# Decode attention with whole key pages, one-map-per-bank scores and indirect value loads; expert weights requested after the last value product

**Profile.** One profiled execution on the slowest core, in us unless ns is written; L12 is line 12 of the kernel. 1 busy time (PEld: TensorE's weight loads), 2 busy tenths in 40 slices (PEclk: granted clock), 3 DMA queues, 4 the chain that ended last, 5 costly groups with the idle time before them and its releaser, 6 DMA issues.

```text
span 711.7 us, 11555 instructions
## 1 busy us (share of the span) xinstructions
PE 598.0 (84%) x4204; PEld 382.5 (54%) x4204; DVE 276.2 (39%) x606; ACT 137.6 (19%) x292; POOL 121.9 (17%) x220
## 2 busy tenths in 40 slices
PE   6999999988995667799997969899898777778674
PEld 5777676455673454465554626566566444444331
DVE  1561269137456682552666551101111000000257
ACT  2000641143334140010100111111111111111122
POOL 6000000012107364330101002112121111111000
PEclk9999999998999598799999789999999999999987
DMA  9430303149009999990079997999999999999582
GB/s 257 169 119 0 119 0 117 46 160 282 3 1 289 309 298 336 295 286 3 10 297 421 422 386 291 417 414 415 416 416 416 415 416 416 416 417 405 208 304 103
DMA packets 58163, 186.99 MB, mean 263 GB/s; under 512 B 11667, under 2 KB 15763, under 8 KB 49410
## 3 DMA queue, kind: packets, MB, share of 16 engines
q1 hardware_dynamic: 44608, 151.96, 56.9%
q0 software_dynamic: 11328, 29.01, 12.2%
q10 hardware_dynamic: 2178, 5.38, 1.9%
HBM read 176.80 MB, written 18.42 MB: 274 GB/s over the span
## 4 chain that ended last, share of the span: by engine, by line
PE 54%; SPq 20%; DMA 10%; DVE 8%; issue 4%; ACT 3%; POOL 0%; POOLq 0%; DVEq 0%; ACTq 0%
PE ps L791 12%; SPq L433 7%; PE ps L987 7%; SPq L436 7%; PE ps L1128 6%; SPq L432 4%; PE ps L840 4%; PE ps L805 4%; DMA arena<-in_w_down_e_dram 4%; PE ps L1151 3%; DMA arena<-in_cache_k_dram 2%; PE ps L928 2%; DVE arena L1610 2%; PE ps L962 2%; ACT arena L1279 1%
## 5 line engine op out<-in xcount | busy, mean ns | idle before, releaser
L1128 PE MATMUL ps<-arena 128*64 128x256 f32 x1088 | 125.3, 387 | 17.9 <-DMA arena<-in_w_up_e_dram 17.1
L1128 PEld LDWEIGHTS ps<-arena 128*64 128x64 f32 x1088 | 89.6, 140 | 58.4 <-DMA arena<-in_w_up_e_dram 16.9
L1849 DVE TENSOR_TENSOR arena<-ps,arena 128x128 f32<-128x128 f32 x34 | 9.9, 291 | 206.4 <-ACT arena L1380 206.4
L791 PE MATMUL ps<-arena 128*128 128x288 f32 x352 | 85.9, 407 | 0.1
L1151 PE MATMUL ps<-arena 128*64 128x512 f32 x272 | 62.1, 597 | 23.1 <-DMA arena<-in_w_down_e_dram 10.9
L791 PEld LDWEIGHTS ps<-arena 128*128 128x128 f32 x352 | 66.8, 190 | 18.8 <-issue 0.5
L987 PE MATMUL ps<-arena 128*128 128x512 f32 x128 | 58.3, 601 | 0.0
L1151 PEld LDWEIGHTS ps<-arena 128*64 128x64 f32 x272 | 21.5, 136 | 52.8 <-issue 52.8
L691 POOL DMA_INDIRECT y_rows<-arena x17 | 17.2, 1012 | 173.9 <-ACT arena L1387 157.4
L576 POOL DMA_DIRECT2D arena<-in_cache_v_dram x64 | 34.9, 545 | 70.5 <-PE ps L964 35.7
L1610 DVE STREAM_TRANSPOSE arena<-arena 128x512 f32<-128x512 f32 x64 | 40.3, 680 | 12.6 <-DMA arena<-in_cache_k_dram 12.3
(11 more groups left out here) (341 smaller groups left out, 750.2 us busy)
## 6 DMA issues: line engine op xcount, KB each, us to landing
arena<-in_w_gate_e_dram SPq DMA_DIRECT2D x34, 1024.0 KB, 15.4
arena<-in_w_up_e_dram SPq DMA_DIRECT2D x34, 1024.0 KB, 23.8
arena<-in_w_down_e_dram SPq DMA_DIRECT2D x34, 1024.0 KB, 25.1
arena<-in_cache_k_dram SPq DMA_DIRECT2D x128, 128.0 KB, 4.9
arena<-in_cache_v_dram POOLq DMA_DIRECT2D x64, 256.0 KB, 7.1
arena<-in_w_in_dram SPq DMA_DIRECT2D x4, 2048.0 KB, 8.1
arena<-in_w_out_dram SPq DMA_DIRECT2D x2, 2048.0 KB, 16.5
x_rows<-arena ACTq DMA_DIRECT2D x8, 512.0 KB, 10.0
```

The lines of the kernel that those rows point to most:

```text
L791: last = mm(ps[:, b + h, 0:HALF], win[n % 2][:, k, m * P:(m + 1) * P], xT[:, k, h * HALF:(h + 1) * HALF], start=k == 0, stop=k == KD - 1)
L1128: last = mm(ps[fh * 64:fh * 64 + 64, u, 0:256], xTm[:, k, u * CAP:(u + 1) * CAP], gu[:, :, k, fh * P:(fh + 1) * P], start=k == 0, stop=k = ...
```

**Timings so far.**

- median of 3 runs: 711.9 us (707.27 to 714.79)
- the profiled execution: 713.39 us, span 711.7 us
- mean granted TensorE clock: 0.947 of full speed
- busy: TensorE: 598.0 us (84%)
- busy: VectorE, ScalarE, GpSimd: 276.2 (39%), 137.6 (19%), 121.9 us (17%)
- moved by DMA: 186.99 MB, mean 263 GB/s

**Computes.**

```python
def _attn_sample(q, k_new, v_new, k_past, v_past, lam):      # 4 heads, 2 maps of 64, values of 128
    s_past = einsum('bqhmd,bkhmd->bhmqk', q, k_past) * scale
    s_new  = einsum('bqhmd,bkhmd->bhmqk', q, k_new) * scale   # causal mask
    p = softmax(concatenate([s_past, s_new], -1), axis=-1)    # of each of the two maps
    w = p[:, :, 0] - lam * p[:, :, 1]
    return einsum('bhqk,bkhv->bqhv', w[..., :P], v_past) + einsum('bhqk,bkhv->bqhv', w[..., P:], v_new)

# layer: z = x @ w_in -> q, k, v, xl, gl
# o = head_rmsnorm(attention(q, k, v));  y = rg_lru(xl, gl)
# x = layer_norm(alpha * x + [o, y] @ w_out)
# x = layer_norm(alpha * x + moe(x))       # 32 experts in 4 groups, top group, top 2 in it, 1024 -> 256 -> 1024
# returned: both x, the new k and v rows, the LRU states and the last conv rows
```

**Patch.** Four parts. Keys: a page is loaded whole, rows 4r + q to partition 32q + r, in one transfer of 128 partitions where there were two of 32; the query block of a (head, 32-column piece) becomes block diagonal over four row quadrants of 8 columns, TensorE contracts all 128 rows, and each map has a PSUM bank of its own. Softmax: maximum and sum are taken for each map, spread over the four column groups by one small matmul each, and VectorE combines the two maps into one set of weights ahead of the transposes, of which three are left; the value product then runs on 8 rows for each head. Values: two indirect loads a sequence, each taking four rows that lie together in DRAM (8 KB) to each partition, by an index table that VectorE builds once; they replace eight direct loads of one page each. Experts: the first three expert weights wait for the last value product instead of `cat`. The transposes move behind the next sequence's scores, and `combined_out` ahead of the turning of keys.

```diff
@@ SyncE: keys
-                    page = ck[bass.ds(at[g] * PAGE, PAGE), :].rearrange("(j w r) c -> w r j c", j=2, w=2)
-                    for w in range(2):
-                        to = 64 * w + 32 * (g % 2)
-                        sp.dma_start(kbufs[KBUF[b]][to:to + 32, g // 2 * 2:g // 2 * 2 + 2, :], page[w]).then_inc(s_kin[KBUF[b]][g // 4], 16)
+                    page = ck[bass.ds(at[g] * PAGE, PAGE), :].rearrange("(r q) c -> q r c", q=4)
+                    sp.dma_start(kbufs[KBUF[b]][:, g, :], page).then_inc(s_kin[KBUF[b]][g // 4], 16)
@@ SyncE: expert weights
-            sp.wait_ge(s_cat, 1)
+            sp.wait_ge(s_pvs, NB)
+            sp.wait_ge(s_glm, 1)
...
                 for u in range(2):
+                    if (slot, u) == (1, 1):
+                        sp.wait_ge(s_cat, 1)
                     at = (2 * slot + u) * TILEW
                     load_gate_up(2 * slot + u, at, s_wgu[slot][u])
                     load_down(2 * slot + u, at + GUW, s_wd[slot][u])
@@ GpSimd: values
-            cv = A["cache_v"][0].rearrange("n s h d -> (n s) (h d)")
+            cv = A["cache_v"][0].rearrange("n (r q) h d -> (n r) (q h d)", q=4)
             def values(b, ready):
-                at = [q.value_load(ptab[0:1, bass.ds(b * NPG + g, 1)], min_val=0, max_val=n_phys - 1) for g in range(NPG)]
                 ready()
-                for g_ in range(NPG):
-                    q.dma_start(vpages[b % 3][g_], cv[bass.ds(at[g_] * PAGE, PAGE), :]).then_inc(s_vin[b % 3], 16)
+                for j in range(2):
+                    q.indirect_dma_start(out=vhalf[b % 3][j].rearrange("p q c -> p (q c)"), out_offset=None, in_=cv,
+                                         in_offset=bass.IndirectOffsetOnAxis(ap=vidx[:, 2 * b + j:2 * b + j + 1], axis=0),
+                                         bounds_check=32 * n_phys - 1, oob_is_err=False).then_inc(s_vin[b % 3], 16)
@@ GpSimd: query
-                for m in range(2):
-                    for a in range(2):
-                        g.tensor_scalar(qcur[b % 2][:, :, 2 * m:2 * m + 2, 16 * a + SD * m:16 * a + SD * m + SD].rearrange("p h c s -> p c h s"),
-                                        qrep[:, 2 * m:2 * m + 2, b * NH * SD:(b + 1) * NH * SD].rearrange("p c (h s) -> p c h s", s=SD),
-                                        half01[:, a:a + 1], None, ALU.mult).then_inc(s_qc, 1)
+                for r in range(4):
+                    g.tensor_scalar(qcur[b % 2][:, :, :, SD * r:SD * r + SD].rearrange("p h c s -> p c h s"),
+                                    qrep[:, :, b * NH * SD:(b + 1) * NH * SD].rearrange("p c (h s) -> p c h s", s=SD),
+                                    quadrant[:, r:r + 1], None, ALU.mult).then_inc(s_qc, 1)
@@ TensorE
...
                 for c in range(4):
                     for h in range(NH):
-                        for w in range(2):
-                            half = slice(64 * w, 64 * w + 64)
-                            last = mm(ps[32 * h:32 * h + 32, w, 0:256], qcur[b % 2][half, h, c, :],
-                                      kbufs[KBUF[b]][half, :, h * P + 32 * c:h * P + 32 * c + 32], start=c == 0, stop=c == 3)
+                        at = h * P + 32 * c
+                        last = mm(ps[32 * h:32 * h + 32, c // 2, 0:256], qcur[b % 2][:, h, c, :], kbufs[KBUF[b]][:, :, at:at + 32],
+                                  start=c % 2 == 0, stop=c % 2 == 1)
...
-                mm(ps[:, 6, 0:1], ident, coef[:, 4 + b % 2:5 + b % 2], start=True, stop=True)
-                mm(ps[:, 6, 1:2], swap, coef[:, 4 + b % 2:5 + b % 2], start=True, stop=True).then_inc(s_swp, 1)
+                mm(ps[:, 6, 0:8], same, spread.rearrange("p q m -> p (q m)"), start=True, stop=True).then_inc(s_swp, 1)
...
-                mm(ps[:, 6, 4:5], ident, coef[:, 2 + b % 2:3 + b % 2], start=True, stop=False)
-                mm(ps[:, 6, 4:5], swap, coef[:, 2 + b % 2:3 + b % 2], start=False, stop=True).then_inc(s_swp, 1)
+                mm(ps[:, 6, 8:10], same, sums[:, b % 2, :], start=True, stop=True).then_inc(s_swp, 1)
             def probs_transpose(b):
-                u = b % 2
-                pe.wait_ge(s_exs, b + 1)
-                for c in range(4):
-                    last = tr(ps[:, 4, c * P:(c + 1) * P], pes[u][:, c * P:(c + 1) * P], ident)
+                u, at = b % 2, b // 4 * 32
+                pe.wait_ge(s_sch, 4 * b + 4)
+                for c in range(2):
+                    last = tr(ps[:, 4, c * P:(c + 1) * P], pes[u][:, 0, c * P:(c + 1) * P], ident)
                 last.then_inc(s_ptp, 1)
-                tr(ps[0:64, 5, 0:P], pes[u][:, 512:576], ident).then_inc(s_ptp, 1)
+                mm(ps[at:at + 32, 4, 2 * P:3 * P], pes[u][:, 0, 2 * P:2 * P + 32], ident, start=True, stop=True).then_inc(s_ptp, 1)
@@ TensorE: sample_values
-                for g in range(NPG):
-                    for h in range(NH):
-                        at = 32 * h + 16 * (g % 2)
-                        mm(ps[32 * h:32 * h + 16, 7, 0:P], pT[:, g // 2, at:at + 16], vpages[b % 3][g][:, h * P:(h + 1) * P], start=g == 0, stop=False)
+                for j in range(2):
+                    for r in range(4):
+                        for h in range(NH):
+                            at = 32 * h + SD * r
+                            mm(ps[32 * h:32 * h + SD, 7, 0:P], pT[:, j, at:at + SD], vhalf[b % 3][j][:, r, h * P:(h + 1) * P],
+                               start=j == 0 and r == 0, stop=False)
@@ TensorE: sample
-                probs_transpose(b)
                 swap_sums(b)
...
                 if b < NB - 1:
                     sample_scores(b + 1)
+                probs_transpose(b)
@@ ScalarE: sample
-                a.activation(pes[u].rearrange("p (k r c) -> p r k c", r=2, c=32), ps[:, 0:2, 0:288].rearrange("p r (k c) -> p r k c", c=32), ACT.Exp,
-                             bias=coef[:, u:u + 1], accum_out=coef[:, 2 + u:3 + u]).then_inc(s_exs, 1)
...
+                for m in range(2):
+                    last = a.activation(pes[u][:, m, :], ps[:, m, 0:288], ACT.Exp, bias=least[:, u, m:m + 1], accum_out=sums[:, u, m:m + 1])
...
@@ VectorE: sample
-                v.tensor_reduce(coef[:, 4 + u:5 + u], ps[:, 0:2, 0:288], AX.XY, ALU.max, negate=True).then_inc(s_mxr, 1)
+                chain(v.tensor_reduce(rowmax, ps[:, 0:2, 0:288], AX.X, ALU.max, negate=True))
+                v.tensor_tensor(spread, quarter.unsqueeze(2).broadcast_to([P, 4, 2]), rowmax.unsqueeze(1).broadcast_to([P, 4, 2]), ALU.mult).then_inc(s_mxr, 1)
                 dve.wait_ge(s_swp, 2 * b + 1)
-                v.tensor_reduce(coef[:, u:u + 1], ps[:, 6, 0:2], AX.X, ALU.min).then_inc(s_mxs, 1)
+                v.tensor_reduce(least[:, u, :], ps[:, 6, 0:8].rearrange("p (q m) -> p m q", m=2), AX.X, ALU.min).then_inc(s_mxs, 1)
...
-                chain(b, v.reciprocal(sc[:, 10 + u:11 + u], ps[:, 6, 4:5]))
-                chain(b, v.tensor_tensor(sc[:, 10 + u:11 + u], sc[:, 10 + u:11 + u], sc[:, 9:10], ALU.mult))
+                chain(v.reciprocal(zinv[:, u, :], ps[:, 6, 8:10]))
+                chain(v.scalar_tensor_tensor(out=ratio, in0=ps[:, 6, 8:9], scalar=zinv[:, u, 1:2], in1=sc[:, 8:9], op0=ALU.mult, op1=ALU.mult))
+                v.scalar_tensor_tensor(out=pes[u][:, 0, :], in0=pes[u][:, 1, :], scalar=ratio[:, 0:1], in1=pes[u][:, 0, :], op0=ALU.mult, op1=ALU.add).then_inc(s_sch, 1)
...
+                if not first:
+                    combined_out(b - 1)
                 if first:
                     norm(NT - 2)
                 if b + 2 < NB:
                     keys_turn(b + 2, 0)
                     keys_turn(b + 2, 1)
-                if not first:
-                    combined_out(b - 1)
```

More of the change, by code:

```diff
@@ L156, in build @@
         osq = area(A_STG + 3 * W, NH, P)
[L157 to L161, removed]
+        dmask, bigm, sel = area(A_MSK, P), area(A_MSK + P, 56), area(A_MSK + P + 56, 32)
+        assert A_MSK + P + 56 + 32 <= A_WIN
+        ioti, iotf = area(A_CAT, 56).bitcast(I32), area(A_CAT + 56, 56)
+        every = area(A_CAT + 368, NH, SD)
+        tab_in, tab_f, rows_f = area(A_CAT + 704, NB * 2, 4).bitcast(I32), area(A_CAT + 768, NB * 2, 4), area(A_CAT + 832, NB * 2)
         lamv = area(A_CAT + 432, 4, BLK)
@@ L167, in build @@
         assert A_TMP + 8 * SEQ <= A_GL and A_KTN + NH * TS <= A_VN and A_LRU + 20 * T <= A_VN
-        def pages(*parts):
-            return [area(at + g * W, W) for at, n in parts for g in range(n)]
         kbufs = [area(at, NPG, W) for at in (A_WIN + NPG * W, A_V1, A_WIN, A_XL)]
-        vpages = [pages((A_QZ + NH * SEQ, 4), (A_K1, 4)), pages((A_V, 8)), pages((A_KN, 4), (A_VN, 4))]
+        vhalf = [[area(at, 4, W) for at in half] for half in ((A_QZ + NH * SEQ, A_K1), (A_V, A_V + 4 * W), (A_KN, A_VN))]
         assert 4 * W <= NH * T and A_QZ + NH * SEQ + 4 * W <= A_X
@@ L178, in build @@
         qcur = [area(at, NH, 4, 32) for at in (A_BD + W, A_PT + 5 * P)]
-        pes = [area(A_QZ, 9 * 64), area(A_QZ + 576, 9 * 64)]
```

(100 more changed lines are left out.)

4 lines of the change are left out of this document (2 added, 2 removed).

**Predicted.** Decode attention was taken as bound by transfers up to the fourth sequence, then by TensorE. The terms -11 + 2 - 1.5 - 5 + 0.5 = -15 took 711.9 to 697 us, between 685 and 708.

**After the run.** New time over old: 1.0998, so slower.

The changed kernel takes 783.14 us as a median of 4 runs (781.17 to 786.54), against 713.35 us for the kernel before in the same comparison. The ratio is 1.0998, 95% interval 1.0918 to 1.1079: about 70 us slower. The profiled execution took 783.12 us, span 781.3 us, at a mean granted clock of 0.914.

A forecast was written before the change was run, and what follows sets the result against it.

The forecast's parts named there:

- key transfers: Decode attention, issue ahead of the late wait for key pages: half as many key transfers take about 2 us off.
- The risk it named: Indirect value loads move far less than direct ones: 6 us more for each of five sequences, about 730 us; slower 0.06.
- The gain it gave to the values: Decode attention, values ahead of the late key pages: 8 KB runs at 415 instead of 311 GB/s, 7 us less.
- The size of the stretch: Decode attention around the late key pages: 11 us less with the wait and slow clock gone, before added VectorE steps.
- The added VectorE steps: First sequences of the decode attention, paced by VectorE: two maxima, the ratio and the weights cost 2 us.
- the fewer transposes and merged swaps: Last sequences of the decode attention: transposes fall from five to three a sequence, 1.5 us less with the merged swaps.
- From the last scores to the first gather: Last sequence of the decode attention: its transposes now wait for VectorE, 0.5 us more.
- The first gather: First gather of expert rows, 8.70 us for 512 KB: early expert weights leave the weight stream drained, 5 us less.

**Why the prediction was wrong.**

The prediction was about 15 us faster, to 697 us; the kernel became 70 us slower.

**The cause.** The changed key load lists its rows as 4 quadrants of 32 rows, quadrants outermost, and such a transfer keeps about 4 of the 16 DMA engines busy. While only keys move the engines are 26% busy in the mean at 101 GB/s. With 2 quadrants outermost they were 14% busy at 52 GB/s and the kernel took 937.36 us; with the page loaded as it lies, 128 rows outermost, each page was issued in 333 instead of 2286 ns and the kernel took 693.85 us, 89.3 us less than with the change, by this one line. With four transfers a page, 32 rows outermost and the rows as far apart in DRAM as in the change, no issue took longer than 1.1 us and the time was 733.26 us, held then for the most part by SyncE's 0.51 us from one issue to the next. The Trainium skill states the rule in DMA: Bandwidth & Descriptors, section "Why a DMA increments its semaphore by 16 and not by 1": the number of engines is the largest up to 16 that divides the slowest dimension of both patterns. By that rule, 4 and 2 engines would show shares of 0.25 and 0.125; the trace agrees with 0.26 and 0.14.

**The step that failed.** The prediction counted key transfers, took 2 us off because half as many are issued, and let the keys' bytes move as before. They moved at 101 GB/s where the kernel before had 290 GB/s with keys alone. It read transfers, bytes and run lengths, and not the order of the pattern's dimensions. The diff showed it: `w r j c` with each `w` a transfer of its own had 32 rows outermost, `q r c` has 4 quadrants. VectorE's wait for key pages went from 12.3 to 104.1 us.

**The risk it named was the wrong one.** The prediction saw the way to a slower kernel in the indirect value loads, and gave 730 us for it. With key pages loaded as they lie, these loads moved 382 GB/s of their queue's time; with direct loads of a page to 32 partitions in their place the kernel took 717.09 and 718.6 us, 23 to 25 us more than 693.85. Against the direct loads to 128 partitions of the kernel before they were not tried.

**The gain it gave to the values belonged to the keys.** The prediction read about 300 GB/s for either queue, put it down to short runs, and took 7 us off for values in runs of 8 KB. The traces show another split. In the kernel before, values alone moved 396 GB/s (368 GB/s in a second stretch) and keys alone 290 GB/s, the DMA engines full each time (shares of 1.00 to 1.07); with key pages loaded as they lie, values alone moved 428 GB/s and keys alone, still in rows of 2 KB, 399 GB/s. The slow loads were those of the keys, to 32 partitions each, and the whole page to 128 partitions was what could mend them. In the change itself the four outermost entries spoiled that. Direct value loads to 32 partitions with 2 and with 8 KB runs took 717.09 and 718.6 us, so there too run length gave nothing.

**The size of the stretch was about right, and that is luck in part.** With key pages loaded as they lie, the time from the fifth sequence's scores to the sixth's fell from 22.97 to 11.01 us, 12.0 us, where 11 us were forecast; the reason given for most of it, the values' runs, was not the one. The added VectorE steps cost 2.7 us over the first four sequences (from the first scores to the fourth 32.4 us against 29.7 us), forecast 2 us. From the sixth scores to the eighth it was 27.2 us against 27.9 us, 0.7 us less, where the fewer transposes and merged swaps were to give 1.5 us over the last sequences. From the last scores to the first gather it was 0.8 us more, forecast 0.5 us.

**The first gather came out nearly as forecast.** Predicted were 5 us less through early expert weights: with them the gather took 4.18 us, with the old wait put back in the same kernel 8.45 us, and that kernel took 697.93 against 693.85 us, a difference within the spread of the runs. In the change itself the gather took 4.28 us, against 8.70 us before.

**The sum** was 15 us for the whole change; without the slow key transfers it came to 18.8 us (712.64 to 693.85 us), though in that kernel keys meet values of other rows of their page. Of this the traces place 12.1 us ahead of the first gather and 4.5 us in it. Of the 12.1 us, 2.8 us were there before the decode attention began (its first scores start at 229.12 against 231.92 us), which nobody had forecast; the granted clock between 160 and 170 us was 1.00 in that run and 0.66 in that of the kernel before, so this may be chance. Some 4 us of the spans lie behind the first gather (288.6 against 284.7 us from its end to the end) and aren't explained. No kernel here has the page loaded as it lies, values loaded to 128 partitions and the reference's output at once, so what the rest of the change is worth in a finished kernel isn't shown.

**What to carry to other kernels.**

Before counting a transfer's bytes and runs, look at the outermost dimension of its patterns: with 4 or 2 entries there on the DRAM side it left DMA engines idle, with 32 and 128 it did not, and making two transfers into one cost almost a factor of three (290 to 101 GB/s). The sign in a profile is a DMA share well under one while a stage waits for DMA, with issues on the queue that last about as long as their data (here 2.3 us for 256 KB at share 0.26). Look at the width of the destination too: full engines brought 240 to 290 GB/s to 32 partitions and 383 GB/s or more to 128. When two queues share the engines, read the rate of each from stretches in which it moves alone; the means of about 300 GB/s for both hid which one was slow. When a change merges transfers, price it by the rate of the new shape, and take the smallest kernel that moves only this line before giving up the rest: here the rest of the change was worth 19 us in a kernel that pairs keys with the values of other rows.

**What the runs showed of the hardware that I had not expected.**

- The rate of a key transfer followed its outermost dimension: 2 entries 52 GB/s, 4 entries 101 GB/s, about 26 GB/s for each engine; whole pages with 128 rows outermost 399 GB/s alone, and 387 GB/s together with the value loads.
- The time of a DMA issue on SyncE is no measure of its cost: 333 ns with few transfers ahead of it, 2.3 us (up to 11.6 us) when the transfers ahead are slow, and 2.3 us for 128 KB as for 256 KB at half the rate.
- Full DMA engines moved less to a narrow destination: direct value loads of 256 KB 240 GB/s to 32 partitions and 396 GB/s to 128, key loads 290 GB/s to 32 partitions and 399 GB/s to 128. To 32 partitions, runs of 8 KB were no better than runs of 2 KB (718.6 and 717.09 us).
